# Where one down product per step is divided, by feed-forward stage

**Trace summary.** How to read it: one execution, slowest core, us unless ns; L and a number is a source line. 1 busy time by engine, 2 the same in 40 slices (tenths; PEclk the granted TensorE clock), 3 DMA queues, 4 the chain that set the end, 5 groups by cost and what they waited for, 6 DMA issues and landing times.

```text
span 1917.8 us, 34177 instructions
## 1 busy us (share of the span) xinstructions
PE 1882.5 (98%) x13466; PEld 1749.6 (91%) x13466; DVE 1228.4 (64%) x1650; ACT 944.7 (49%) x1295; POOL 55.6 (3%) x90
## 2 busy tenths in 40 slices
PE   9999999999999999999999999999999999999998
PEld 8999999999998889999899998899989998879997
DVE  5666766675555646665766689666666665877665
ACT  5444544454446645444544458644454446455443
POOL 0000100000000000000100000100000000010000
PEclk9999999999999999999999999999999999999999
DMA  7555355545553135555554442655545553344552
GB/s 283 198 197 197 140 197 197 186 167 200 185 198 128 67 138 194 195 197 197 198 196 186 155 143 102 238 198 197 190 161 201 186 198 117 132 147 172 196 197 99
DMA packets 61217, 338.83 MB, mean 177 GB/s; under 512 B 6816, under 2 KB 7200, under 8 KB 32736
## 3 DMA queue, kind: packets, MB, share of 16 engines
q1 hardware_dynamic: 59184, 330.00, 46.5%
q0 software_dynamic: 1968, 7.93, 1.2%
HBM read 336.85 MB, written 1.05 MB: 176 GB/s over the span
## 4 chain that ended last, share of the span: by engine, by line
PE 91%; DVE 4%; ACT 2%; issue 1%; POOL 1%; DMA 0%; SPq 0%; DVEq 0%; ACTq 0%; POOLq 0%
PE X L1545 56%; PE Y L1545 34%; DVE xl L1054 1%; ACT hiA L545 1%; DVE loA L1027 1%; PE X L1579 0%; ACT xh L585 0%; DVE h L1097 0%; DVE arena L1338 0%; DMA cols<-in_cols 0%; POOL rstd L445 0%; PE Y L1932 0%; DVE xs L1090 0%; DVE h L1081 0%; ACT act_s L568 0%
## 5 line engine op out<-in xcount | busy, mean ns | idle before, releaser
L1545 PE MATMUL X<-xh,hiA 128*128 128x256 f32 x2592 | 722.8, 279 | 5.9 <-DVE xl L1054 2.7
L1545 PE MATMUL X<-xl,hiA 128*128 128x256 f32 x2592 | 718.4, 277 | 0.0
L1545 PE MATMUL X<-xh,loA 128*128 128x256 f32 x2592 | 717.9, 277 | 0.0
L1027 DVE TENSOR_TENSOR loA<-rawA,hiA 128x2048 fp32r<-128x2048 f32 x220 | 504.0, 2291 | 273.4 <-ACT hiA L545 273.0
L1545 PEld LDWEIGHTS X<-xh,hiA 128*128 128x128 f32 x2592 | 487.5, 188 | 10.0 <-issue 4.3
L1545 PEld LDWEIGHTS X<-xl,hiA 128*128 128x128 f32 x2592 | 488.6, 189 | 0.3
L1545 PEld LDWEIGHTS X<-xh,loA 128*128 128x128 f32 x2592 | 488.2, 188 | 0.0
L545 ACT ACTIVATE hiA<-rawA 128x2048 fp32r<-128x2048 f32 (+1 forms) x234 | 423.4, 1810 | 57.9 <-PE Y L1545 30.5
L1545 PE MATMUL Y<-hiB,act_hl 128*128 128x512 f32 (+1 forms) x872 | 275.7, 348 | 0.0
L1545 PE MATMUL Y<-hiB,act_hh 128*128 128x512 f32 x704 | 275.2, 391 | 0.0
L1545 PE MATMUL Y<-loB,act_hh 128*128 128x512 f32 x704 | 275.0, 391 | 0.0
(11 more groups left out here) (242 smaller groups left out, 2055.8 us busy)
## 6 DMA issues: line engine op xcount, KB each, us to landing
rawA<-in_wa SPq DMA_DIRECT2D x221, 1024.0 KB, 5.4
rawB<-in_wb SPq DMA_DIRECT2D x181, 512.0 KB, 3.5
row_gain<-in_rows POOLq DMA_DIRECT2D x8, 512.0 KB, 6.5
arena<-in_gla POOLq DMA_DIRECT2D x1, 1280.0 KB, 10.3
h<-in_x SPq DMA_DIRECT2D x2, 512.0 KB, 4.6
out<-h SPq DMA_DIRECT2D x2, 512.0 KB, 2.6
arena<-in_pool POOLq DMA_DIRECT2D x1, 768.0 KB, 7.0
arena<-in_taps POOLq DMA_DIRECT2D x1, 576.0 KB, 4.5
```

Of the source, the lines that this page charges most:

```text
L1027: nc.vector.tensor_tensor(loA[p][:, :], rawA[p][:, :], hiA[p][:, :].bitcast(f32), ALU.subtract).then_inc(a_lo, 1)
L1545: return say(nc.tensor.matmul(*args, **kw))
```

**Starting point.**

| what | value |
|---|---|
| time, median of 2 runs | 1921.61 us (1921.25 to 1921.96) |
| profiled execution: time | 1919.71 us |
| profiled execution: span | 1917.8 us |
| TensorE busy | 1882.5 us, 98% |
| TensorE weight loads busy | 1749.6 us, 91% |
| VectorE busy | 1228.4 us, 64% |
| ScalarE busy | 944.7 us, 49% |
| granted TensorE clock, mean | 0.997 |

**Computes.**

```python
def swiglu_2(x, w_in, w_out):
    a, b = jnp.split(x @ w_in, 2, axis=-1)
    return (jax.nn.silu(a) * b) @ w_out
```

**Patch.** A table gives each of the eight feed-forward stages the number of the product that is divided and the column of the cut. Before, it was (11, 256) in all. Number of instructions and columns stay the same.

```diff
+        SPLITS = ((11, 128), (11, 384), (9, 256), (10, 256), (8, 256), (5, 256), (11, 192), (2, 256))
...
-                    if first or not (t and half):
+                    number, cut = SPLITS[s["ffn"]]
+                    if first or number // 3 != 2 * t + half:
                         return by_tokens(out_ap, ah, al, wh, wl, first, last)
-                    mm(out_ap, ah, wh, start=False, stop=False)
-                    mm(out_ap, ah, wl, start=False, stop=False)
-                    mm(out_ap[:, 0:256], al, wh[:, 0:256], start=False, stop=False)
-                    return mm(out_ap[:, 256:512], al, wh[:, 256:512], start=False, stop=last)
+                    for i, (lhs, rhs) in enumerate(((ah, wh), (ah, wl), (al, wh))):
+                        if i == number % 3:
+                            mm(out_ap[:, 0:cut], lhs, rhs[:, 0:cut], start=False, stop=False)
+                            ins = mm(out_ap[:, cut:512], lhs, rhs[:, cut:512], start=False, stop=last and i == 2)
+                        else:
+                            ins = mm(out_ap, lhs, rhs, start=False, stop=last and i == 2)
+                    return ins
```

**Forecast.** The prediction took TensorE, busy in 98% of the span, to bound the kernel. A gain of 4.2 us and a cost of 2.1 us summed to -2.1 us, so about 1920 us, with 1913 to 1926 as the range.

**Outcome.** Run time went up by 0.91%.

The kernel takes 1938.16 us after the change (2 runs, 1937.94 to 1938.39) against 1921.61 us before: ratio 1.0091, 95% interval 1.0075 to 1.0107. It is slower by 16.5 us, outside the predicted range. The profiled execution has a span of 1936.1 us, 18.3 more than before, with the same 13466 products. TensorE's share and the chain look as before.

The account below looks back on a forecast made before the run.

Parts of the forecast that it names:

- An equal division is free wherever it stands: Down products: two pieces of 256 columns take 0.23 us together, as much as an undivided product, so the place costs nothing.
- For 2% each of the 168 steps with a division would have had to change by 0.23 us: Feed-forward steps: moving 2%, 38 us, needs a whole down product's length per step; chance 0.01 each for faster or slower.
- forecast gain of up to 4.2 us: Five stages where the divided product no longer stands last: 105 steps times 0.04 us, nearly all of it counted.
- the lost time: 0.04 us a step: about 0.02 after the divided product, 0.02 in the twelve down products beyond 24 x 113.3 ns.
- the slower case that the prediction allowed for: The lost 0.04 us belongs to the handover between down and gate products; only short pieces' 2.1 us remain, giving 1924 us.
- short pieces cost: Unequally cut down products: a piece of 128 costs 0.042 us in 42 steps, one of 192 14 ns in 21; 2.1 us.

**Why the prediction was wrong.**

The main cause: the gate and up products, which the change does not touch, run at one of two steady paces, 113.3 ns (quick) or about 117.7 ns (slow) apart, and the down products just ahead of them can switch from one to the other. In the last four feed-forward stages the new division no longer brings the quick pace. The 48 gate and up products of a step then take 5.65 us instead of 5.46, in every second step of the fifth stage and in all steps of the sixth to eighth. These four stages became 14.6 us longer of 18.3 us in the span. With product 11 cut at 256 again in these four stages alone, the kernel took 1923.11 us, against 1938.16 with the whole change and 1921.15 before. With no down product divided and one gate product divided at 128 instead, the products ahead of it stood 0.12 us apart and the last 38 behind it 113.2 ns, so the pace can turn in the middle of the stream.

- "An equal division is free wherever it stands" is the step that failed. It was read from the two pieces' own time, 0.23 us, the same as an undivided product. That reading was right, but the price lies behind the pieces. Of the twelve down products, equal divisions of 7, 9, 10 and 11 were followed by the quick pace, of 8 in every second step, and of 0, 2, 3, 5 and 6 by the slow one. Where an unequal cut lies counts as well: product 11 cut at 128, 288 or 384 was followed by the quick pace, cut at 192, 224 or 320 by the slow one. Without any division all eight stages were slow and the kernel took 1947.98 us.
- For 2% each of the 168 steps with a division would have had to change by 0.23 us, and the prediction saw nothing that pointed to that. In the sixth to eighth stages a step did grow by about 0.2 us (3.9, 4.6 and 3.7 us over some 20 steps each). The trace before pointed to it: the first step of each stage divides nothing, and its 48 products took 5.65 us (1234.05 to 1239.70 in the sixth). Only one step from inside the loop had been read.
- The forecast gain of up to 4.2 us, from moving the division away from the end of the down products, did not come. In the two stages with an equal division of product 9 or 10, which kept the quick pace, the stretch grew by 0.2 and 0.1 us. With product 9 divided the twelve down products took 2.76 us instead of 2.74 and the 48 behind them 5.46 as before, so no part of the lost time was saved. That is nearer to the slower case that the prediction allowed for, in which this time belongs to the handover between down and gate products.
- That short pieces cost was right, and their price was too low. The piece of 128 was put at 0.042 us and that of 192 at 0.014, in all 2.1 us. The first two stages, cut at 128 and 384, grew by 1.2 us each, 0.057 us in each of 21 steps (1.2 / 21). The seventh, cut at 192, grew by 0.7 us more than the equally slow sixth (4.6 - 3.9). In all that is about 3.1 us.

More than half of that shortfall was a misreading. The two prices came from eight products of 128 columns in the trace before, read as 99 ns apart because the next product starts 0.79 us after the first of them. But that next product is of another kind and starts about 0.03 us behind the eighth. The eight take 1.04 us from the first start to the last end, and one of them lasts 274 ns:

```profile
L2202 PE MATMUL X<-ident,xs 128*128 128x128 f32 x16 | 2.3, 274 | 0.1
```

So their starts are 109 ns apart ((1.04 - 0.274) / 7). With 109 in place of 99 the pieces of 128 cost 52 ns in 42 steps and those of 192 cost 24 ns in 21, an estimate of 2.7 us in all, nearer to the 3.1.

The short piece's price can also be seen in the loads. The last down product of a step in the first stage after the change, cut at 128, and the gate product behind it, then the weight loads of the same stretch:

```profile
101.14 0.45 PE L1547 MATMUL Y<-hiB,act_hl 128*128 128x128 f32 x2
101.43 0.28 PE L1547 MATMUL X<-xh,hiA 128*128 128x256 f32 x1
```

```profile
100.92 0.41 PEld L1547 LDWEIGHTS Y<-hiB,act_hl 128*128 128x128 f32 x2
101.26 0.19 PEld L1547 LDWEIGHTS X<-xh,hiA 128*128 128x128 f32 x1
101.43 0.19 PEld L1547 LDWEIGHTS X<-xl,hiA 128*128 128x128 f32 x1
```

The two pieces take 0.29 us instead of 0.23. The second load of the pair starts at 101.14 (100.92 + 0.41 - 0.19), with the first piece; that piece needs about 0.06 us, but the next load starts 0.12 us later by these rounded times, at 101.26. A piece of 128 columns thus holds up the stream about as long as one of 256, which fits the 0.057 us. The smallest distance of two load starts among these products in the trace after is 108 ns, close to the 113.3 ns in which 256 columns pass.

The Trainium skill, "TensorE: Matmul & The Clock Gate", section "LDWEIGHTS (loading the stationary operand)", puts a load at its columns divided by 1.2, in ns; for 128 columns that is an estimate of 107 ns. The smallest distance of load starts in this trace, 108 ns, agrees; the row of one load lasts longer, 188 ns, as the rows of loads that follow each other overlap. The section "Back-to-back issue gap" of the same page of the Trainium skill says that the spacing in a stream of loads and products is set by both, and the short pieces here agree.

So the gate products lie where loading and streaming take almost the same time. That this near tie is why two paces can exist is argued from these numbers; no run changed the load alone. Shown is that two paces exist, that a division ahead or in the middle switches from one to the other, and what the switch is worth. Which cuts switch, and why 192, 224 and 320 do not, stays open. So does why the same division of product 8 led to the slow and to the quick pace in turn.

**What to carry to other kernels.**

Where a product's streaming time nearly equals its weight load's, look at the distance between starts over all steps, those outside the loop too: a step that differs from the others may show a second pace, as the first step of each stage did here. A small edit is then to be priced by the products behind it, which here it sped up or slowed down by about 4%, and not only by its own duration. Keep a division that looks useless until the kernel has been measured without it. And take the distance of starts within one row of equal products, not up to the start of the next kind.

**What the runs showed of the hardware.**

- TensorE held either pace over whole streams of 48 products, with a granted clock of 1.00 and no wait: 5.46 or 5.65 us. At the slow pace every third weight load took 192 ns; at the quick one, once it was steady, all took 188.
- More instructions were quicker: with no down product divided, 168 products fewer, the kernel took 1947.98 us, and 1921.15 with them.
- Eight products of 128 columns, each with its own weight load, started 109 ns apart, hardly closer than products of 256 columns at the quick pace (113.3 ns).
- One product of 256 columns divided at 128 in the middle of the stream turned the pace from 0.12 us to 113.2 ns for the last 38 products of the 48; one divided at 192 in another stage left it at 117.6 ns.
- With product 8 of the down products divided, the 48 behind it took 5.65 and 5.46 us in turn, from step to step.
